# Moving the gate projection of a two-layer decoder trunk from ahead of the attention to between its units

**Profile.** The page is one execution under the profiler, slowest core; times in us unless marked ns, Lnnn a source line. Parts: engine busy times, 40 slices in busy tenths (PEclk is TensorE's granted clock), DMA queues, the critical chain, the costliest instruction groups (busy, mean ns, idle before and its releaser), DMA issues.

```text
span 1653.5 us, 20816 instructions
## 1 busy us (share of the span) xinstructions
PE 1600.5 (97%) x7633; PEld 1331.9 (81%) x7634; DVE 1291.3 (78%) x1293; ACT 1017.7 (62%) x931; POOL 57.8 (3%) x55
## 2 busy tenths in 40 slices
PE   7999989999999998999999999999999999999996
PEld 6887778888788777888888888888888888888885
DVE  5786574545777656889888888888888888888897
ACT  5557334333454723776776776776776776776773
POOL 0000000000000000000000000100100100100000
PEclk9999999999999997999999999999999999999998
DMA  9552256656446146699999999999999999999991
GB/s 331 172 183 77 91 180 216 200 178 194 163 144 210 52 153 227 229 373 324 375 376 325 373 372 328 360 383 327 375 370 325 375 372 325 375 371 326 376 370 70
DMA packets 230074, 452.59 MB, mean 274 GB/s; under 512 B 9856, under 2 KB 15488, under 8 KB 230016
## 3 DMA queue, kind: packets, MB, share of 16 engines
q1 hardware_dynamic: 226064, 447.57, 76.5%
q10 hardware_dynamic: 3952, 4.26, 0.9%
HBM read 450.75 MB, written 1.05 MB: 273 GB/s over the span
## 4 chain that ended last, share of the span: by engine, by line
PE 94%; DVE 3%; ACT 1%; DMA 1%; issue 0%; DVEq 0%; SPq 0%; ACTq 0%
PE bank L1284 28%; PE bank L1286 28%; PE bank L1285 28%; PE bank L1654 4%; PE bank L1599 2%; PE bank L1419 1%; ACT split L376 1%; DMA raw<-w_in_dram 1%; PE bank L1442 0%; PE bank L1441 0%; PE bank L1587 0%; DVE split L382 0%; PE bank L1588 0%; DVE xT L814 0%; PE bank L1440 0%
## 5 line engine op out<-in xcount | busy, mean ns | idle before, releaser
L398 DVE TENSOR_TENSOR split<-raw,split 128x2048 fp32r<-128x2048 f32 x327 | 748.5, 2292 | 113.5 <-ACT split L393 113.1
L393 ACT CAST split<-raw 128x2048 fp32r<-128x2048 f32 x327 | 625.8, 1914 | 185.3 <-PE bank L1286 185.3
L1284 PE MATMUL bank<-split,xeT 128*128 128x512 f32 x896 | 354.5, 396 | 1.4 <-DVE xeT L814 1.4
L1286 PE MATMUL bank<-split,xeT 128*128 128x512 f32 x896 | 349.6, 390 | 0.0
L1285 PE MATMUL bank<-split,xeT 128*128 128x512 f32 x896 | 348.9, 389 | 0.0
L376 ACT CAST split<-raw 128x2048 fp32r<-128x2048 f32 (+3 forms) x97 | 176.4, 1819 | 251.7 <-PE bank L1286 250.0
L382 DVE TENSOR_TENSOR split<-raw,split 128x2048 fp32r<-128x2048 f32 (+3 forms) x97 | 210.9, 2177 | 150.1 <-ACT split L376 149.6
L1284 PE MATMUL bank<-split,xT 128*128 128x512 f32 (+2 forms) x544 | 212.0, 390 | 9.0 <-DVE xT L814 5.0
L1285 PE MATMUL bank<-split,xT 128*128 128x512 f32 (+2 forms) x544 | 209.8, 386 | 0.0
L1286 PE MATMUL bank<-split,xT 128*128 128x512 f32 (+2 forms) x544 | 209.6, 385 | 0.0
L1286 PEld LDWEIGHTS bank<-split,xeT 128*128 128x128 f32 x896 | 168.1, 188 | 35.9
(11 more groups left out here) (226 smaller groups left out, 1376.3 us busy)
## 6 DMA issues: line engine op xcount, KB each, us to landing
raw<-moe_w_dram SPq DMA_DIRECT2D x330, 1024.0 KB, 5.7
raw<-w_in_dram SPq DMA_DIRECT2D x32, 1024.0 KB, 6.2
raw<-dense_w_dram SPq DMA_DIRECT2D x30, 1024.0 KB, 5.1
raw<-w_out_dram SPq DMA_DIRECT2D x8, 1024.0 KB, 5.1
early<-moe_w_dram SPq DMA_DIRECT2D x6, 1024.0 KB, 12.6
raw<-w_o_mla_dram SPq DMA_DIRECT2D x4, 1024.0 KB, 5.1
raw<-w_o_dsa_dram SPq DMA_DIRECT2D x4, 1024.0 KB, 5.0
raw<-w_in_dram SPq DMA_DIRECT2D x4, 912.0 KB, 4.7
```

The source lines that it names most:

```text
L393: act.copy(split[:, n % SPLIT, HEAD, :], landing(n, j)[:, :]).then_inc(heads_made, 1)
L398: dve.tensor_tensor(split[:, n % SPLIT, REST, :], landing(n, j)[:, :], split[:, n % SPLIT, HEAD, :].bitcast(F32), ALU.subtract).then_inc(r ...
L1284: pe.matmul(out_, act_[REST], w[HEAD], start=first, stop=False)
L1286: return pe.matmul(out_, act_[HEAD], w[REST], start=False, stop=last)
```

**Starting point.**

| | before |
|---|---|
| median of 3 runs (lowest to highest) | 1655.17 us (1655.15 to 1675.27) |
| profiled execution: its own time, its span | 1655.34 us, 1653.5 us |
| TensorE matmul busy | 1600.5 us, 97% |
| VectorE busy | 1291.3 us, 78% |
| ScalarE busy | 1017.7 us, 62% |
| chain of waits that ended last | TensorE 94%, VectorE 3%, ScalarE 1%, DMA 1% |

**Task.**

```python
c_q, c_kv, k_r, dq, dk, dv, iq, ik, iw, gates = split_cols(x @ w_in)      # 1024 -> 4552 columns, the last 2048 are gates
y_a = mla_branch(c_q, c_kv, k_r, pos, g_q, w_uq, g_kv, w_ukv) @ w_o_mla   # 8 heads, causal attention
y_b = dsa_branch(dq, dk, dv, iq, ik, iw, pos) @ w_o_dsa                   # 8 heads, each query keeps its 64 best-scored keys
g = jax.nn.sigmoid(gates.astype(jnp.float32)).astype(x.dtype)
merged = g[..., :D_MODEL] * y_a + g[..., D_MODEL:] * y_b
return merged @ w_out
```

**Patch.** The input projection keeps five chunks. The sixth (chunk 5) is computed between the turns of keys and queries; the last three are cut into 24 pieces of six matmuls and placed among the attention units, with their unit splits and bank copies on VectorE and ScalarE. Seven of the eight rounds of the key search move as well: three ahead of the first unit, four behind units 0 to 3. Sigmoids are taken later, in place. The banks are dealt out anew. The heads of the MLA branch are normed and turned while the sparse branch ends, and both its output projections come before those of the sparse branch.

```diff
+ATT = 1 + sum(c < C_GA for c in STARTS[1:])
...
-    return ([("in", l, c, k) for c in range(NCH) for k in range(2)] + [("uq", l, 0), ("uq", l, 1), ("ukv", l)]
-            + [(w, l, h) for h in range(2) for w in ("oa", "ob")] + [("out", l, h, k) for k in range(2) for h in range(2)])
+    return ([("in", l, c, k) for c in range(ATT) for k in range(2)] + [("uq", l, 0), ("uq", l, 1), ("ukv", l)]
+            + [("in", l, c, k) for c in range(ATT, NCH) for k in range(2)] + [(w, l, h) for w in ("oa", "ob") for h in range(2)] + [("out", l, h, k) for k in range(2) for h in range(2)])
...
+        def proj_bank(c, t):
+            if c < ATT:
+                return bank[(T * c + t) % 4]
+            return bank[(6 if c == ATT else 2) + t]
+        def gate(l, h, t, b):
+            return proj[:, t, (C_GB if b else C_GA) + h * W:(C_GB if b else C_GA) + (h + 1) * W], 8 * l + 4 * b + 2 * h + t + 1
...
+                def chunk_tile(c, t):
                     c0, n = CHUNKS[c]
-                    for t in range(T):
-                        k = T * c + t
-                        act.wait_ge(proj_mm, T * NCH * l + k + 1)
-                        src, dst = bank[k % 4], proj[:, t, c0:c0 + n]
-                        raw_cols = max(0, min(n, C_GA - c0))
-                        if raw_cols == n:
-                            act.copy(dst, src[:, 0:n]).then_inc(proj_ev, 1)
-                        elif raw_cols == 0:
-                            act.activation(dst, src[:, 0:n], ACT.Sigmoid).then_inc(proj_ev, 1)
-                        else:
-                            act.copy(dst[:, 0:raw_cols], src[:, 0:raw_cols])
-                            act.activation(dst[:, raw_cols:n], src[:, raw_cols:n], ACT.Sigmoid).then_inc(proj_ev, 1)
+                    act.wait_ge(proj_mm, T * (NCH * l + c) + t + 1)
+                    act.copy(proj[:, t, c0:c0 + n], proj_bank(c, t)[:, 0:n]).then_inc(proj_ev, 1)
+                def sigmoids(h, b):
+                    for t in range(T):
+                        act.wait_ge(proj_ev, T * NCH * (l + 1))
+                        g, _ = gate(l, h, t, b)
+                        act.activation(g, g, ACT.Sigmoid).then_inc(gates, 1)
...
+                    if i == 0:
+                        head(17)
+                    if i == 2:
+                        head(18)
+                    if i in (3, 4):
+                        chunk_tile(6, i - 3)
+                    if i == 5:
+                        head(19)
+                    if i == 6:
+                        head(20)
+                    if i in (7, 8):
+                        chunk_tile(7, i - 7)
+                    if i == 9:
+                        head(21)
+                    if i == 11:
+                        head(22)
+                    if i in (13, 15):
+                        chunk_tile(8, (i - 13) // 2)
+                    if i == 15:
+                        head(23)
...
+                        best_keys(range(0, 1))
+                    if m == 8:
+                        for t in range(T):
+                            ropes_dsa(t, True)
+                    if m == 9:
                         latents_rest()
-                    if 8 <= m < 16:
-                        best_keys(range(R * (m - 8) // 8, R * (m - 7) // 8))
-                    if m == 16:
-                        selection()
-                rest(18 + SPLIT)
+                for t in range(T):
+                    ropes_dsa(t, False)
+                rest(13)
+                dve.wait_ge(uq_ev, 4 * (l + 1))
+                for t in range(T):
+                    rope(heads_of(qm[:, t, :], HEADS)[:, :, NOPE:QK], t, HEADS, ROPE, rope32, (qm_roped, T * l + t + 1))
+                rest(14)
...
+                keys_turned(0)
+                rest(15)
+                keys_turned(1)
+                rest(16)
+                best_keys(range(1, 4))
...
                 for u in range(16):
                     maxima(u)
+                    if u == 0:
+                        rest(17)
+                    if u < 4:
+                        best_keys(range(4 + u, 5 + u))
                     if u == 4:
-                        rest(19 + SPLIT)
+                        rest(18)
+                    if u == 5:
+                        selection()
+                    if u == 7:
+                        rest(19)
                     if u == 8:
-                        rest(20 + SPLIT)
-                    if u == 12:
+                        rest(20)
+                    if u == 10:
                         norm_heads(0)
-                norm_heads(1)
-                for m in range(2):
+                    if u == 11:
+                        rest(21)
+                    if u == 13:
+                        rest(22)
...
+                def gate_mla(h):
+                    for t in range(T):
+                        ga, ready = gate(l, h, t, 0)
+                        dve.wait_ge(gates, ready)
+                        dve.wait_ge(ya_mm, 2 * l + h + 1)
+                        ins = dve.tensor_tensor(ga, ga, bank[4 * (1 - h) + t][:, :], ALU.mult)
+                    step(ins)
...
+                heads_rest(0)
+                norm_heads(1)
+                rest(23)
+                gate_mla(0)
+                heads_rest(1)
+                rest(24)
+                gate_mla(1)
...
+            def chunk(c, half, t, blocks_=range(4)):
...
+                if half == 0 and blocks_[0] == 0:
+                    if 2 <= c < ATT:
+                        pe.wait_ge(proj_ev, base + T * c + t - 3)
+                    if c == ATT:
+                        pe.wait_ge(uq_ev, 4 * (l + 1))
+                    if c == ATT + 1:
+                        pe.wait_ge(dsa_ev, 4 * (l + 1))
+                    if c > ATT + 1:
+                        pe.wait_ge(proj_ev, base + T * (c - 1) + t + 1)
+                for i in blocks_:
+                    ins = product(pe, proj_bank(c, t)[:, 0:n], x_at(4 * half + i, t), cols(w, i),
                                   half == 0 and i == 0, half == 1 and i == 3)
-                if half:
+                if i == 3 and half:
                     ins.then_inc(proj_mm, 1)
-                elif t == T - 1:
+                elif i == 3 and t == T - 1:
                     ins.then_inc(half_mm, 1)
+            def gate_piece(f):
+                chunk(ATT + 1 + f // 8, f // 4 % 2, f // 2 % 2, range(f % 2 * 2, f % 2 * 2 + 2))
...
-            for m in range(2 * NCH):
+            for m in range(2 * ATT):
...
+            chunk(ATT, 0, 0)
+            keys_turn(0)
+            chunk(ATT, 0, 1)
+            keys_turn(1)
+            queries_turn(0)
+            dsa_turn(0, C_DQ, dq_roped)
+            chunk(ATT, 1, 0)
+            queries_turn(1)
+            dsa_turn(1, C_DK, dsa_roped)
+            chunk(ATT, 1, 1)
...
+            f = 0
             for i in range(16 + 3):
                 if i < 16:
                     qk(i)
+                    gate_piece(f)
+                    f += 1
                 if 2 <= i < 18:
                     turn_probs(i - 2)
+                if 2 <= i < 10:
+                    gate_piece(f)
+                    f += 1
                 if i >= 3:
                     pv(i - 3)
+                if i == 17:
+                    pe.wait_ge(proj_ev, base + T * NCH)
+                    heads_turn(0)
...
+            pe.wait_ge(o_rest, 4 * l + 2)
+            branch_tile("oa", 0, 0, 0)
+            branch_tile("oa", 0, 0, 1).then_inc(ya_mm, 1)
+            heads_turn(1)
+            branch_tile("oa", 0, 1, 0)
+            branch_tile("oa", 0, 1, 1).then_inc(ya_mm, 1)
+            pe.wait_ge(o_rest, 4 * (l + 1))
+            for t in range(T):
+                branch_tile("ob", 1, 0, t).then_inc(y_mm, 1)
+            for t in range(T):
+                branch_tile("ob", 1, 1, t).then_inc(y_mm, 1)
+                turn_merged(0, t)
+            pe.wait_ge(m_rest, 4 * l + 1)
...
```

More of the change, by code:

```diff
@@ L65 @@
 assert STARTS[0] + W >= C_GA
+ATT = 1 + sum(c < C_GA for c in STARTS[1:])
+assert (ATT, NCH) == (5, 9)
 def chunks_to(col):
@@ L170, in build @@
         xT = put("xT", [P, 2, KD, SEQ], r_xT, F32R)
-        qm = put("qm", [P, T, HEADS * QK], r_xT)
         r_proj = region(T * D_IN * 4)
@@ L202, in build @@
         dT = put("dT", [P, 2, 4, SEQ], r_dT)
+        qm = put("qm", [P, T, HEADS * QK], r_dT + 2048)
         qTd, kTd = dT[:, 0], dT[:, 1]
@@ L263, in build @@
         sin_in, trig_done, tables = sem("sin_in_ready"), sem("trig_done"), sem("rope_tables_ready")
-        proj_mm, proj_ev = sem("proj_mm"), sem("proj_evacuated")
+        proj_mm, proj_ev, gates, dq_roped = sem("proj_mm"), sem("proj_evacuated"), sem("gates_ready"), sem("dsa_q_roped")
         idx_roped, dsa_roped, qm_roped = (sem(n) for n in ("idx_roped", "dsa_roped", "qm_roped"))
@@ L725, in latents_turned @@
                         ins.then_inc(c_ev, 1)
-                for m in range(2 * NCH):
+                for m in range(2 * ATT):
```

(224 more changed lines are left out.)

2 lines of the change are left out of this document (removed).

**Effect.** Run time went up by 0.59%.

The changed kernel takes 1664.28 us (median of 10 runs, 1662.65 to 1666.16), beside 1655.16 us before. The ratio is 1.0059 with a 95% interval of 1.0049 to 1.0069: 9.1 us slower. Some executions of the kernel before, one of ten here, take about 1675 us at a lower mean clock; ratios and differences leave them out. The profiled execution spans 1661.2 us, against 1653.5: 7.7 us more.

The account below looks back on a forecast made before the run. TensorE was taken to bound the kernel: 11 to 13.5 us a layer to be had, less 3 to 4 us for new waits, leaves about 9 a layer, 19 in all. Forecast 1636 us, range 1622 to 1652 us.

Parts of the forecast that it names:

- That last step: In the attention, maxima queued behind splits on VectorE come late; 3 to 4 us a layer were subtracted for these waits.
- VectorE's queue between the turns and the last attention unit: Six splits (13.3 us) and the search falling wholly into TensorE's waits: each layer loses some 3 us net, 1661 us.
- The size of what could be gained: TensorE's gaps in turns and attention plus clock losses through the branches: at most 11 to 13.5 us a layer.
- two of its three terms: Layer 1: 4.7 us idle in turns, attention start and head norming; lowered clock, 1.7 us over 13.2 and 1.8 over 30.
- Its 9 us a layer: Gain left in each layer after 3 to 4 us for new waits; given as 19 us in all.
- The third term: Sparse attention: 0.33 us of waiting in a turn, over eight to sixteen units 2.6 to 5.3 us.
- The clock: Granted clock of 0.87 over 13.2 us costs 1.7 us; 0.94 over the branches' first 30 us costs 1.8 us.
- The experts: Behind the changed part; they should keep the gain, since TensorE sets their pace; no size given.

**Why the prediction was wrong.**

It forecast 1636 us and a gain of 19; the change lost 9.1 us. The gaps that it counted between the attention's units and in the turns were to be filled with the moved work, less 3 to 4 us a layer for new waits, taken as maxima that queue behind splits on VectorE. That last step failed. The new waits cost 13.4 us a layer, the slow clock with them: with the order of VectorE's and ScalarE's work mended in three steps and every other part of the change kept, the kernel took 1637.5 us, 26.8 us less than the changed kernel. Between the two profiled executions TensorE's waits fell from 46.9 to 28.6 us, and its busy time from 1600.7 to 1592.4 us. That 1637.5 is only 1.5 us from the forecast is chance: the forecast held waits that this kernel no longer has, and gaps inside the attention that never were there.

- **The main cause was not seen.** The change takes four chunks out of the input projection, and the latents' path then has one unit of TensorE work beside it instead of six. TensorE stands for 7.0 us a layer ahead of the query up-projection while ScalarE splits a later unit (1.91 us), VectorE follows (2.29 us), and only then makes the latents' rests (2.60 us). Putting the latents' rests first in VectorE's program brought 8.9 of the 9.1 us back (1655.4 us). Making the latents as late in the kernel before, with their rests behind the same kind of split and nothing else changed, made that kernel slower by 15.1 us (1670.3 us) with the same 7.0 us wait. The prediction looked at the places where work was put in, and not at the place where it was taken out: the cover that the latents lost had no term in its sum.

- **VectorE's queue between the turns and the last attention unit**, as the way to a slower kernel, was given 1661 us, and 1664.3 was measured, but by another way; the nearness is luck. The largest wait lies ahead of the turns. In the attention TensorE waits for VectorE for 1.5 us a layer, at its start, and for ScalarE and issue for 1.8 at its end; the 47.8 us between them hold no idle time in layer 1. What was right is that VectorE's program order is the danger: once the latents' wait was gone, 3.5 us a layer of it came back at the first keys, and once those were served, 3.3 us at the first maximum. The page PSUM — Partial Sum Buffer of the Trainium skill, section Engine vs sequencer instructions, says that ScalarE's and VectorE's queues are strictly first in, first out; the trace agrees, with the needed rests of 2.60 us standing behind a split of 2.29 us that was not yet needed.

- **The size of what could be gained** was given as 11 to 13.5 us a layer; 8.9 were realised with almost no wait left ((1655.2 - 1637.5) / 2). That is about what two of its three terms make: 4.7 us of idle time in the turns and at both ends of the attention, and 3.5 us for a granted clock of 0.87 and 0.94. (Its 9 us a layer also make 18, not 19.) The third term, 2.6 to 5.3 us for waits inside the attention units, was not there: an idle time of 0.33 us, read from the timeline of one unit, stood ahead of the weight load, which has a row of its own, while the matmul row had no gap. The chain of waits shows it, first a unit of the kernel before, then one of the changed kernel with a piece in it (start, length, what):

```profile
562.59 0.85 PE bank L1419 x4
563.44 0.48 PE bank L1654 x3
563.91 0.17 PE bank L1440 x2
564.08 0.22 PE bank L1441 x2
564.31 0.22 PE bank L1442 x2
564.53 0.85 PE bank L1419 x4
```

```profile
569.43 0.85 PE bank L1527 x4
570.28 0.41 PE bank L1368
570.69 0.21 PE bank L1369
...
571.73 0.33 PE bank L1779 x3
572.06 0.17 PE bank L1554 x2
572.23 0.22 PE bank L1555 x2
572.45 0.22 PE bank L1556 x2
```

  The unit takes 1.94 us alone and 3.24 us with a piece of six matmuls. The turn is shorter by 0.15 us (0.48 to 0.33), so the piece does gain something there; but its first matmul takes 0.41 us where the next takes 0.21, and 0.20 us go back. The pieces all in one block ahead of the attention made layer 0 shorter by 1.9 us, which agrees.

- **The clock** was counted as a loss to be had back, rightly: in layer 1 the attention's start and the branches went from 0.87 and 0.94 to 1.00. The long wait took part of it away again: behind it the first matmul of the up-projection takes 0.69 us, the next eight 0.32 us each and those after them 0.18, which is 1.1 us a layer for the eight alone. The page TensorE: Matmul & The Clock Gate of the Trainium skill, Part 1, says that the throttled state is the default and that activity releases it; the trace agrees, with a granted clock of 0.74 over the stretch that holds the wait and 1.00 ahead of it. With all pieces in one block it agrees less well: there the clock stayed at its lower level over 18.5 us in which the matmul records have no gap.

- **The experts** keep what the mixer gains or loses, as forecast. Their part, from the first matmuls that pick an expert's tokens to the end of the span, took 1006.6 us before (646.9 to 1653.5), 1005.9 after the change (655.3 to 1661.2) and 1005.7 in the kernel of 1637.5 us (628.8 to 1634.5).

**What to carry to other kernels.**

Where a change takes work away from a place, ask which latency that work was covering: list what is started before it and used behind it, and what stands ahead of it on its engine. On an engine with a program order, put what another engine waits for ahead of what is only prepared for later, and after each such mend look again, since the wait moves to the next use of the same queue (here from the latents to the keys to the first maximum) until the last one is gone. An idle time ahead of a weight load is not idle time of the matmuls.

**What the runs showed of the hardware.**

With the gate pieces in one block ahead of the attention (1670.9 us), the same sixteen attention units ran at a granted clock of 1.00 in layer 0, and in layer 1 at 0.52 over 18.5 us, though the records show TensorE busy in all of that stretch. Two stretches of layer 0, then the slow one of layer 1 (length, busy of TensorE's matmuls, its weight loads, VectorE, ScalarE, GpSimd; clock, DMA):

```profile
142.00:160.00 18.00, 16.65 (x113) 13.95 (x111) 9.16 (x49) 14.90 (x47) 0.00 (x0) 1.00 0.18 61
160.00:180.00 20.00, 18.39 (x127) 15.17 (x126) 10.44 (x44) 14.83 (x44) 0.00 (x0) 1.00 0.01 2
...
574.00:592.50 18.50, 18.50 (x77) 15.48 (x77) 3.34 (x21) 7.37 (x26) 0.00 (x0) 0.52 0.01 1
```

In layer 1 the first units of the sparse branch took 1.94 us and the slow ones about 3.57. With the pieces spread among the units the clock stayed at 1.00 while they ran, in both layers. An attention of small float32 matmuls can thus lose TensorE's upper clock (2.4 GHz to 1.2): in the 12 us before the fall TensorE had one wait, of 0.6 us, about 1 us ahead of it. Why one layer lost it and the other did not stays open.
